# RWKV chunk matrices and their inverse as one stage, with products, transposes and updates in a new order

**Profiler page.** The page is one execution under the profiler, slowest core; times in us unless marked ns, Lnnn a source line. Parts: engine busy times, 40 slices in busy tenths (PEclk is TensorE's granted clock), DMA queues, the critical chain, the costliest instruction groups (busy, mean ns, idle before and its releaser), DMA issues. The chain is left out here.

```text
span 3042.0 us, 36506 instructions
## 1 busy us (share of the span) xinstructions
PE 2804.1 (92%) x16062; PEld 1954.0 (64%) x16062; DVE 758.0 (25%) x1522; ACT 430.1 (14%) x871; POOL 0.2 (0%) x4
## 2 busy tenths in 40 slices
PE   6989989888898988888999998999999999989998
PEld 3655434333566332223888887888888888788887
DVE  2231212111432111012111455421121143654112
ACT  2032111110222110001000312110010031211000
POOL 0000000000000000000000000000000000000000
PEclk9999999999999999999999999999999999999999
DMA  9222899999854999999335431134434453303340
GB/s 393 97 126 92 351 427 427 427 428 427 347 221 166 404 428 428 426 428 427 132 138 194 147 127 69 70 116 148 165 125 166 152 179 117 130 3 115 135 165 28
DMA packets 59383, 691.52 MB, mean 227 GB/s; under 512 B 10384, under 2 KB 13072, under 8 KB 14448
## 3 DMA queue, kind: packets, MB, share of 16 engines
q1 hardware_dynamic: 55408, 685.59, 55.9%
q10 hardware_dynamic: 3840, 3.93, 0.4%
HBM read 688.45 MB, written 1.05 MB: 227 GB/s over the span
## 5 line engine op out<-in xcount | busy, mean ns | idle before, releaser
L1346 PE MATMUL banks<-main,weight_ring 128*128 128x256 f32 x2560 | 559.4, 379 | 6.6 <-DVE main L1441 6.6
L1346 PEld LDWEIGHTS banks<-main,weight_ring 128*128 128x128 f32 x2560 | 486.1, 190 | 74.0 <-issue 8.1
L1052 PE MATMUL banks<-weight_ring,main 128*64 128x512 f32 (+1 forms) x1520 | 467.1, 609 | 22.4 <-DMA weight_ring<-in_up 18.1
L1357 PE MATMUL banks<-main,weight_ring 128*128 128x256 f32 x1408 | 310.4, 379 | 0.0
L1357 PEld LDWEIGHTS banks<-main,weight_ring 128*128 128x128 f32 x1408 | 267.5, 190 | 36.4
L1550 PE MATMUL banks<-main,weight_ring 128*128 128x256 f32 x1248 | 275.8, 381 | 0.0
L1078 PE MATMUL banks<-weight_ring,main 128*32 128x512 f32 (+1 forms) x752 | 239.9, 625 | 25.3 <-issue 25.3
L1550 PEld LDWEIGHTS banks<-main,weight_ring 128*128 128x128 f32 x1248 | 236.9, 191 | 36.2 <-issue 4.5
L1052 PEld LDWEIGHTS banks<-weight_ring,main 128*64 128x64 f32 (+1 forms) x1520 | 134.1, 126 | 172.9 <-issue 172.3
L1437 DVE TENSOR_TENSOR main<-banks,tmp 128x256 f32<-128x256 f32 x88 | 37.4, 425 | 697.1 <-PE banks L1346 695.2
L1168 DVE TENSOR_TENSOR main<-banks,main 64x512 f32<-64x512 f32 (+1 forms) x64 | 44.3, 692 | 504.4 <-ACT main L1140 504.4
(11 more groups left out here) (392 smaller groups left out, 2797.1 us busy)
## 6 DMA issues: line engine op xcount, KB each, us to landing
weight_ring<-in_up SPq DMA_DIRECT2D x60, 2048.0 KB, 30.4
weight_ring<-in_down SPq DMA_DIRECT2D x45, 2048.0 KB, 28.6
weight_ring<-in_f_in SPq DMA_DIRECT2D x44, 2048.0 KB, 8.1
weight_ring<-in_gate SPq DMA_DIRECT2D x35, 2048.0 KB, 24.9
weight_ring<-in_mix_in SPq DMA_DIRECT2D x24, 2048.0 KB, 8.4
weight_ring<-in_ada_w SPq DMA_DIRECT2D x23, 2048.0 KB, 17.5
weight_ring<-in_f_out SPq DMA_DIRECT2D x44, 1024.0 KB, 4.8
constants<-in_gate SPq DMA_DIRECT2D x15, 2048.0 KB, 27.1
```

The lines of the kernel that those rows point to most:

```text
L1052: m = pe.matmul(K.PS[64 * j:64 * j + S * CAP, hf, :], x, w[j][:, k, :], start=k == 0, stop=k == KC - 1, tile_position=(0, 64 * j))
L1346: m = pe.matmul(K.PS[:, 4 + c, g * SEQ:(g + 1) * SEQ], w[:, k, g, c * P:(c + 1) * P], H[:, k, :], start=g + k == 0, stop=g == 1 and k == K ...
L1357: m = pe.matmul(K.PS[:, o // 2, (o % 2) * SEQ:(o % 2 + 1) * SEQ], w[:, c, o * P:(o + 1) * P], hid[:, b, c, :], start=first and c == 0 and ...
```

**Starting point.**

- time, median of 3 runs (lowest to highest): 3046.58 us (3038.13 to 3048.18)
- profiled execution, its own time: 3043.83 us
- profiled execution, span: 3042.0 us
- TensorE (PE) busy: 2804.1 us, 92%
- weight loads (PEld) busy: 1954.0 us, 64%
- VectorE (DVE) busy: 758.0 us, 25%
- ScalarE (ACT) busy: 430.1 us, 14%
- mean granted TensorE clock: 0.971

**Reference program.**

```python
def _rwkv7_recurrence(r, w, k, v, kk, b):
    def step(S, inp):
        r_t, w_t, k_t, v_t, kk_t, b_t = inp
        sa = jnp.einsum('bhvk,bhk->bhv', S, kk_t)
        S = (S * w_t[:, :, None, :]
             - sa[..., :, None] * b_t[:, :, None, :]
             + v_t[..., :, None] * k_t[:, :, None, :])
        return S, jnp.einsum('bhvk,bhk->bhv', S, r_t)
    ...
    _, ys = lax.scan(step, S0, xs)
```

**Modification.** The two stages become one, `rwkv_inverse_stage`, with six semaphores of its own. The first stage's products and transposes are ordered anew (LT and RB first, then Bt turned, MT, Q turned, RK, Kt turned, V turned), and VectorE makes `off`, X and XT between the four masks. In the levels the product for X carries a semaphore of its own, and X is updated before XT. The products with XT at the end are cut into the two halves: queries and values of half 0, then of half 1. X, XT, Pr and off lie in other arrays. The core of the diff; `product`, unchanged, and the removed stage, which stands above, are left out:

```diff
+def rwkv_inverse_stage(K, Q, R, Kt, Bt, V, LT, MT, RK, RB, Vt, Ktt, Btt, Qtt, X, XT, Pr, off, levels, eye, MV, U, XQ):
...
+            def form(pair, a, b):
                 m = units(lambda c, i, o, h, f, p: pe.matmul(
+                    K.PS[o, 2 * pair + h % 2, (unit(c, h) % NH) * CH:(unit(c, h) % NH + 1) * CH], a[f, p, c * CH:(c + 1) * CH],
                     b[f, p, c * CH:(c + 1) * CH], start=unit(c, h) % NH == 0, stop=c >= 2 and p == 3, skip_group_check=True))
+                K.mark(m, K.formed)
+
+            def turn(pair, a):
                 for i in range(TT):
                     for c in range(4):
+                        m = pe.transpose(K.PS[:, 2 * pair + i, c * P:(c + 1) * P], a[:, c, i * P:(i + 1) * P], K.ident)
+                K.mark(m, K.flipped)
...
+            def queries(g):
+                for i in range(TT):
+                    for p in range(4):
+                        for c in (2 * i, 2 * i + 1):
+                            o, f, h = slice((c % 2) * CH, (c % 2) * CH + CH), slice(g * CH, (g + 1) * CH), 2 * p + g
+                            m = pe.matmul(K.PS[f, 2 + c % 2, (2 * p + i) * CH:(2 * p + i + 1) * CH], Qtt[o, i, h * CH:(h + 1) * CH],
+                                          XT[o, unit(c, h), :], start=i + p == 0, stop=i == 1 and p == 3, skip_group_check=True)
+                return m
+
+            def values(g):
+                for i in range(TT):
+                    for p in range(4):
+                        for c in (2 * i, 2 * i + 1):
+                            o, h = slice((c % 2) * CH, (c % 2) * CH + CH), 2 * p + g
+                            m = pe.matmul(K.PS[o, i, h * CH:(h + 1) * CH], XT[o, unit(c, h), :], MV[o, i, h * CH:(h + 1) * CH],
+                                          start=h == 0, stop=h == NH - 1, skip_group_check=True)
+                return m
+
+            form(0, Bt, Q)
+            form(1, Bt, R)
+            turn(2, Bt)
+            form(3, Kt, Q)
+            pe.wait_ge(K.masked.h, K.masked.at(1))
+            turn(0, Q)
+            pe.wait_ge(K.masked.h, K.masked.at(2))
+            form(1, Kt, R)
+            pe.wait_ge(K.flipread.h, K.flipread.at(1))
+            turn(2, Kt)
+            pe.wait_ge(K.masked.h, K.masked.at(3))
+            turn(3, V)
+            pe.wait_ge(K.flipread.h, K.flipread.at(2))
             pe.wait_ge(K.dve.h, K.dve.at(1))
             for g in range(2):
                 K.mark(product(0, off, X, g), K.pe)
+            pe.wait_ge(K.flipread.h, K.flipread.at(4))
             K.mark(paired_units(lambda c, i, o, h, f, p: pe.matmul(
                 K.PS[o, 6 + i, h * CH:(h + 1) * CH], MT[o, unit(c, h), :], Vt[o, i, h * CH:(h + 1) * CH],
                 start=h == 0, stop=h == NH - 1, skip_group_check=True)), K.pe2)
+            pe.wait_ge(K.masked.h, K.masked.at(4))
             for b in range(1, LEVELS):
                 for g in range(2):
                     pe.wait_ge(K.dve.h, K.dve.at(2 * b + g))
                     K.mark(product(0, off, X, g), K.pe)
                 for g in range(2):
                     pe.wait_ge(K.act.h, K.act.at(2 * b - 1 + g))
+                    pe.wait_ge(K.dve2.h, K.dve2.at(2 * b - 2 + g if b > 1 else 1))
                     if b < LEVELS - 1:
-                        product(2, XT, Pr, g)
-                    K.mark(product(4, Pr, XT, g), K.pe)
-            pe.wait_ge(K.dve.h, K.dve.at(2 * LEVELS + 1))
-            K.mark(paired_units(lambda c, i, o, h, f, p: pe.matmul(
-                K.PS[f, 2 + c % 2, (2 * p + i) * CH:(2 * p + i + 1) * CH], Qtt[o, i, h * CH:(h + 1) * CH],
-                XT[o, unit(c, h), :], start=i + p == 0, stop=c >= 2 and p == 3, skip_group_check=True)), K.pe)
+                        K.mark(product(2, XT, Pr, g), K.inverse)
+                    K.mark(product(4, Pr, XT, g), K.inverseT)
+            pe.wait_ge(K.dve2.h, K.dve2.at(2 * LEVELS - 2))
+            queries(0)
             pe.wait_ge(K.act2.h, K.act2.at(1))
-            K.mark(paired_units(lambda c, i, o, h, f, p: pe.matmul(
-                K.PS[o, i, h * CH:(h + 1) * CH], XT[o, unit(c, h), :], MV[o, i, h * CH:(h + 1) * CH],
-                start=h == 0, stop=h == NH - 1, skip_group_check=True)), K.pe)
+            values(0)
+            pe.wait_ge(K.dve2.h, K.dve2.at(2 * LEVELS - 1))
+            K.mark(queries(1), K.pe)
+            K.mark(values(1), K.pe)
...
+            def masked(n, pair, out, mask):
+                v.wait_ge(K.formed.h, K.formed.at(n + 1))
+                K.mark(v.tensor_tensor(out, K.PS[:, 2 * pair:2 * pair + 2, :].rearrange("p i (h t) -> p (i h) t", h=NH),
+                                       bc(mask, 1, TT * NH), ALU.mult), K.masked)
+
+            def mask(b):
+                return v.tensor_tensor(off, LT, bc(levels[:, b, :], 1, TT * NH), ALU.mult)
+
+            masked(0, 0, LT, K.strict)
+            masked(1, 1, RB, K.incl)
+            v.wait_ge(K.flipped.h, K.flipped.at(1))
+            v.wait_ge(K.masked.h, K.masked.at(1))
+            st(mask(0))
+            masked(2, 3, MT, K.strict)
+            v.wait_ge(K.flipped.h, K.flipped.at(2))
+            K.mark(v.tensor_copy(X, bc(eye, 1, TT * NH)), K.dve)
+            v.wait_ge(K.dve.h, K.dve.at(1))
+            K.mark(v.tensor_tensor(XT, X, off, ALU.subtract), K.dve2)
+            masked(3, 1, RK, K.incl)
+            v.wait_ge(K.pe.h, K.pe.at(2))
+            v.wait_ge(K.dve2.h, K.dve2.at(1))
+            st(mask(1))
+            for g in range(2):
+                K.mark(v.tensor_tensor(of(X, g), of(X, g), K.PS[:, g, :].rearrange(flat, h=NH), ALU.subtract), K.dve)
+            for b in range(1, LEVELS):
+                if b < LEVELS - 1:
+                    v.wait_ge(K.pe.h, K.pe.at(2 * b + 2))
+                    v.wait_ge(K.dve.h, K.dve.at(2 * b + 1))
+                    st(mask(b + 1))
+                for g in range(2):
+                    if b < LEVELS - 1:
+                        v.wait_ge(K.inverse.h, K.inverse.at(2 * b - 1 + g))
+                        K.mark(v.tensor_tensor(of(X, g), of(X, g), K.PS[:, 2 + g, :].rearrange(flat, h=NH), ALU.subtract), K.dve)
+                    v.wait_ge(K.inverseT.h, K.inverseT.at(2 * b - 1 + g))
+                    if b > 1:
+                        v.wait_ge(K.dve2.h, K.dve2.at(2 * b - 2 + g))
+                    K.mark(v.tensor_tensor(of(XT, g), of(XT, g), K.PS[:, 4 + g, :].rearrange(flat, h=NH), ALU.subtract), K.dve2)
+            v.wait_ge(K.dve2.h, K.dve2.at(2 * LEVELS - 1))
+            v.wait_ge(K.pe.h, K.pe.at(2 * LEVELS + 1))
...
+            for n, (pair, out) in enumerate(((2, Btt), (0, Qtt), (2, Ktt), (3, Vt))):
+                a_.wait_ge(K.flipped.h, K.flipped.at(n + 1))
+                K.mark(a_.activation(out, K.PS[:, 2 * pair:2 * pair + 2, :], ACT.Copy), K.flipread)
+            for b in range(1, LEVELS):
+                for g in range(2):
+                    a_.wait_ge(K.pe.h, K.pe.at(2 * b + 1 + g))
+                    K.mark(a_.activation(of(Pr, g), K.PS[:, g, :].rearrange(flat, h=NH), ACT.Copy), K.act)
+                if b == 1:
+                    a_.wait_ge(K.pe2.h, K.pe2.at(1))
+                    K.mark(a_.activation(MV, K.PS[:, 6:8, :], ACT.Copy), K.act2)
+            a_.wait_ge(K.act.h, K.act.at(2 * LEVELS - 2))
+            a_.wait_ge(K.flipread.h, K.flipread.at(4))
...
-        rwkv_matrices_stage(K, c4(f0), c4(z0), c4(z1), c4(d1), c4(z2), mat(z3), mat(z4), mat(z5), mat(f2), tok(e0), tok(e1), tok(s2), tok(s3))
-        rwkv_inverse_stage(K, mat(z3), mat(f0), mat(d1), mat(z1), mat(z2), K.const("levelsT", CONST2).rearrange("p (b t) -> p b t", b=6),
-                           K.const("eye2", CONST2), mat(z4), tok(e0), tok(s3), tok(z4), tok(z1), c4(z2))
+        rwkv_inverse_stage(K, c4(f0), c4(z0), c4(z1), c4(d1), c4(z2), mat(z3), mat(z4), mat(z5), mat(f2), tok(e0), tok(e1), tok(s2), tok(s3),
+                           mat(f0), mat(d0), mat(z2), mat(d1), K.const("levelsT", CONST2).rearrange("p (b t) -> p b t", b=6),
+                           K.const("eye2", CONST2), tok(z4), tok(z1), c4(z2))
```

More of the change, by code:

```diff
@@ L154, in __init__ @@
         self.rest = sig("second_half_landed")
+        self.formed = sig("pair_products_formed")
+        self.masked = sig("pair_matrices_masked")
+        self.flipped = sig("chunk_inputs_turned")
+        self.flipread = sig("chunk_inputs_read")
+        self.inverse = sig("inverse_products")
+        self.inverseT = sig("inverse_transpose_products")
         self.split = set()
@@ L2048, in rwkv_inverse_stage @@
     with K.nc.Block() as block:
[L2049 to L2093, removed]
@@ L2095, in _ @@
         @block.tensor
         def _(pe):
+            def form(pair, a, b):
+                m = units(lambda c, i, o, h, f, p: pe.matmul(
+                    K.PS[o, 2 * pair + h % 2, (unit(c, h) % NH) * CH:(unit(c, h) % NH + 1) * CH], a[f, p, c * CH:(c + 1) * CH],
+                    b[f, p, c * CH:(c + 1) * CH], start=unit(c, h) % NH == 0, stop=c >= 2 and p == 3, skip_group_check=True))
```

(26 more changed lines are left out.)

**Predicted.** It took the stage as bound by hand-overs between engines, with TensorE standing still: 5.0, 1.6, 0.2 and 1.8 us saved less 0.3 lost make 8.3 us a layer, 16.6 in two, so 3030 us, 3019 to 3040 with 8 chances in 10.

**Outcome.** New time over old: 0.9942, so faster.

The changed kernel takes 3027.93 us (median of 7 runs, 3021.92 to 3030.37) against 3046.86 us for the kernel before beside it: a ratio of 0.9942, 95% interval 0.9930 to 0.9954, so 14 to 21 us less. The ratio is taken over all runs but one of the kernel before, which took 3342.42 us, and so is not quite that of the two medians. The profiled execution took 3022.27 us with a span of 3020.5 us and a mean granted clock of 0.974.

The account below looks back on a forecast made before the run.

Parts of the forecast that it names:

- The pause: Front of the inverse stage: X, mask and XT made early start the first product at 11.2 us, not 16.2; 5.0 us saved.
- The clock kept up: First inverse products: without idle time 64 instructions take about 2.05 us instead of 3.68; 1.6 us, plus 0.2 after them.
- X ahead of XT: Levels: updating X first hides TensorE's 0.45 us wait before each of four levels; 1.8 us saved.
- The split of queries and values: Stage end: half 0 starts earlier, but halves may lose the fast rate and copies still chain; 0.3 us lost.
- The sum: Both layers' stages: all gains less the loss at the end, 8.3 us a layer, 16.6 us in two layers.
- Nothing takes it back: The changed stretches: weight DMA is nearly idle there (share 0.01), so nothing seen that takes the gain back.
- The way to be slower: Five levels: slow clock lasts without the pause, +21 us a layer, about 3072 us; slower by over 0.3% given 0.04.

**Why the prediction was right, and which terms were off.**

The main cause of the outcome (3027.9 us against 3046.9, a ratio of 0.9942) is that TensorE no longer stands still in front of the inverse. Before, it paused 4.8 us in each layer between the last transpose of the inputs and the first inverse product, while ScalarE copied, the stage closed and VectorE made three arrays one after another. With these arrays made early the pause is gone; with them made late again, behind ScalarE's copies, in the otherwise changed kernel it was back at 4.5 us, and with it the fallen clock: 3040.3 us against 3043.5 for the kernel before beside it, a ratio of 0.9991 (0.9978 to 1.0003), and 6.1 of the 8.3 us that the change saves in a layer were lost.

- **The pause, 5.0 us a layer forecast.** The mechanism was right, the size a little large: the first inverse product came 4.28 us earlier (16.16 and 15.87 us after the stage's start, now 11.51 and 11.96). The step took layer one's 16.2 us for both layers and 11.2 us for the new way there; the slow clock of the stage's own first products lasts longer in some layers than in others (in the changed kernel the granted clock from 4 to 6 us after the stage's start was 0.95 in layer one, and from 3.5 to 5.5 us it was still 0.50 in layer two), and the way took 11.0 to 12.2 us in the runs that have the early arrays. By an estimate the larger part of the pause was the arrays' late place, and the rest the closing of the stage: the run with the late arrays also had VectorE wait for ScalarE's copies, as the closing did, and 1.76 us of its 4.5 us of pause were that wait. So the closing's part was between 0.3 us and about 2 us; it was not measured alone.
- **The clock kept up, 1.8 us a layer forecast.** Right: 1.58 us measured. That it is the clock was shown by itself: with transposes whose result nobody reads added in the pause of the kernel before, and nothing else changed, the granted clock behind it went from 0.58 to 1.00, the 64 instructions of the first products took 2.08 us instead of 3.68, and 1.80 us a layer were saved up to level one. The changed kernel loses 0.22 us of these again, where TensorE waits 0.27 us for X before level one.
- **X ahead of XT, 1.8 us a layer forecast, 0.45 us in each of four levels.** The mechanism was right and the size too small: a level went from 6.27 to 5.60 us, 0.67 us less, and with the old order put back alone the stage lost 2.69 us a layer again (the kernel took 3027.3 us, which shows neither this nor its absence, with an interval 11 us wide). The step that failed is reading the cost of a wait from the idle column. The row's busy time of 5.81 us has in it the whole duration of the last product, with nothing new started beside it; in an unbroken row the same 192 instructions take 5.60. So a wait cost the idle time of 0.46 us and 0.21 us of running out before it.
- **The split of queries and values, 0.3 us a layer lost.** About right: from the end of the last update of XT to the end of the copy of U it takes 4.35 us with whole sets (the kernel before) and 4.59 with halves (the changed kernel), 0.24 us more. With the split alone undone, in one run, layer one went back to 4.35 and layer two to 4.49.
- **The sum, 8.3 us a layer and 16.6 in all.** Measured 8.29 a layer in the traces. That it fits to the last digit is luck: the pause came out 0.7 us smaller, the clock 0.2 us smaller, and the levels with the end 0.9 us larger (2.43 against 1.8 less 0.3).
- **Nothing takes it back.** Right: behind the last of the two stages both kernels took 336.1 to 336.2 us. The weight DMA's share of 0.01, which this step leaned on, holds for the stretches behind the first; the first has 0.31, before and after.
- **The way to be slower, a slow clock that lasts through the levels for want of a pause.** It did not happen: the five levels ran at 1.00. A pause costs the clock here and does not restore it.

The Trainium skill, in "TensorE: Matmul & The Clock Gate", section "What's actually happening", says that the throttled state is the default and that activity releases it. These runs agree: 0.58 behind the pause, 1.00 when the pause was filled with work whose result nobody read.

**What to carry to other kernels.**

Look in front of a chain of dependent products for small arrays that need only an early result, and make them while the engine of the products still has other work: the gain is the pause and also the clock behind it. Where an engine waits in a loop, measure from start to start against an unbroken stretch of the same instructions, since the idle column leaves out the running out of the last one. And judge a change of half a per cent by the stretch that it touches, cut at the same instructions: here spans moved by 8 us through code that no kernel had changed.

**What the runs showed of the hardware.**

The clock fell in the pause of 4.8 us, or right behind it, and came back late. Stretches of the kernel before, through the pause and the products behind it, in layer one and then in layer two:

```profile
1861.30:1863.00 1.70, 0.00 (x0) 0.00 (x0) 0.11 (x1) 1.12 (x2) 0.00 (x0) 1.00 0.00 0
1863.00:1866.00 3.00, 0.00 (x0) 0.00 (x0) 2.94 (x3) 0.00 (x0) 0.00 (x0) 0.72 0.01 3
1866.00:1867.00 1.00, 0.97 (x18) 0.97 (x20) 0.00 (x0) 0.00 (x0) 0.00 (x0) 0.50 0.06 16
...
1870.00:1871.00 1.00, 1.00 (x26) 1.00 (x23) 1.00 (x2) 0.00 (x0) 0.00 (x0) 0.50 0.00 0
1871.00:1872.00 1.00, 1.00 (x38) 1.00 (x37) 1.00 (x2) 0.00 (x0) 0.00 (x0) 0.93 0.00 0
...
2663.00:2666.30 3.30, 0.00 (x0) 0.00 (x0) 3.05 (x3) 0.00 (x0) 0.00 (x0) 1.00 0.01 2
2666.30:2668.00 1.70, 1.70 (x34) 1.70 (x36) 0.00 (x0) 0.00 (x0) 0.00 (x0) 0.54 0.00 0
...
2670.00:2671.00 1.00, 1.00 (x42) 1.00 (x39) 1.00 (x1) 0.00 (x0) 0.00 (x0) 1.00 0.00 0
```

In layer one TensorE stood still from 1861.23 (1849.87 plus 11.36) to 1866.03. The mean granted clock was still 1.00 in the first part of the pause and 0.72 in the second, so it went to its lower level (0.50, 1.2 of 2.4 GHz) while nothing ran, and it stayed there through about 5 us of unbroken products, up to about 1871. In layer two the same pause was granted 1.00 to its end, then 0.54 in the first 1.7 us of products and 1.00 again less than 4 us after the first, so the loss differs from layer to layer (6.08 and 5.52 us to level one, 6.16 and 6.40 with the arrays made late).

Queries as 64 instructions that alternate among all four pairs of input and output halves took 0.98 us from their start to that of the values behind them (1902.86 less 1901.88), or 15 ns each. Of the same queries in two halves, each writing one half of the partitions, 29 instructions took 0.87 us (1888.84 less 1887.97), or 30 ns each. At these rates 64 instructions cost about 0.9 us more (an estimate), and starting a half earlier paid for all but 0.24 us of that.
